# Two of four expert groups on 128 gathered token slots each, the groups ordered by size on the chip

**Trace summary.** How to read it: one execution, slowest core, us unless ns; L and a number is a source line. 1 busy time by engine, 2 the same in 40 slices (tenths; PEclk the granted TensorE clock), 3 DMA queues, 4 the chain that set the end, 5 groups by cost and what they waited for, 6 DMA issues and landing times. The chain is left out here.

```text
span 1531.5 us, 21156 instructions
## 1 busy us (share of the span) xinstructions
PE 1496.9 (98%) x8530; PEld 1282.8 (84%) x8530; DVE 1156.7 (76%) x1593; ACT 792.0 (52%) x1124; POOL 26.3 (2%) x31
## 2 busy tenths in 40 slices
PE   8997999999999999999999999999999999999998
PEld 6885988888888888878788888888888787888886
DVE  6797698888877977767678887778877676778654
ACT  7546564444455553556456554455534655465541
POOL 0021000000000000000000000000000000000000
PEclk9999999999999999999999999999999999999999
DMA  8123387777747787543237876677776333367550
GB/s 340 69 97 114 138 308 294 291 293 307 265 179 273 278 288 265 215 162 114 83 138 271 287 267 255 239 288 261 272 274 240 138 113 108 138 237 244 180 191 28
DMA packets 57008, 327.07 MB, mean 214 GB/s; under 512 B 6592, under 2 KB 6976, under 8 KB 27456
## 3 DMA queue, kind: packets, MB, share of 16 engines
q1 hardware_dynamic: 55440, 322.76, 57.3%
q10 hardware_dynamic: 1472, 2.97, 0.5%
HBM read 324.65 MB, written 1.05 MB: 213 GB/s over the span
## 5 line engine op out<-in xcount | busy, mean ns | idle before, releaser
L286 DVE TENSOR_TENSOR wlo<-raw,whi 128x2048 fp32r<-128x2048 f32 (+2 forms) x236 | 533.7, 2265 | 104.7 <-ACT whi L279 103.9
L279 ACT ACTIVATE whi<-raw 128x2048 fp32r<-128x2048 f32 (+2 forms) x236 | 445.8, 1895 | 150.6 <-PE ps L1541 141.8
L1306 PE MATMUL ps<-hreg_r,whi 128*128 128x512 f32 x1760 | 420.1, 391 | 0.8 <-DVE mix L1480 0.4
L1306 PEld LDWEIGHTS ps<-hreg_r,whi 128*128 128x128 f32 x1760 | 324.1, 188 | 64.6 <-issue 0.7
L1315 PEld LDWEIGHTS ps<-hreg_r,wlo 128*128 128x128 f32 x1760 | 225.4, 191 | 8.3
L1315 PE MATMUL ps<-hreg_r,wlo 128*128 128x256 f32 x1760 | 228.8, 283 | 0.0
L1474 ACT ACTIVATE mix<-ps 128x512 f32<-128x512 f32 x109 | 65.2, 598 | 277.5 <-PE ps L1315 277.5
L321 DVE CUSTOM_DVE_ANT_0 adaw<-adaw,crow,colp 128x1024 f32<-128x1024 f32 x144 | 182.6, 1279 | 23.4 <-DMA adaw<-in_wada 23.2
L1533 PE MATMUL ps<-whi,ireg_r 128*128 128x512 f32 x480 | 149.6, 392 | 1.1 <-ACT ireg_r L1434 1.1
L1537 PE MATMUL ps<-wlo,ireg_r 128*128 128x512 f32 x480 | 148.0, 389 | 0.0
L1541 PE MATMUL ps<-whi,ireg_r 128*128 128x512 f32 x480 | 147.9, 389 | 0.0
(11 more groups left out here) (357 smaller groups left out, 1653.6 us busy)
## 6 DMA issues: line engine op xcount, KB each, us to landing
raw<-in_wu SPq DMA_DIRECT2D x230, 1024.0 KB, 5.7
adaw<-in_wada SPq DMA_DIRECT2D x144, 512.0 KB, 5.0
raw<-in_wu SPq DMA_DIRECT2D x4, 568.0 KB, 5.7
raw<-in_wu SPq DMA_DIRECT2D x2, 544.0 KB, 5.4
x<-in_x SPq DMA_DIRECT2D x2, 512.0 KB, 4.4
out<-hreg SPq DMA_DIRECT2D x2, 512.0 KB, 2.7
crow<-in_c ACTq DMA_DIRECT2D x1, 512.0 KB, 7.7
greg<-in_cst ACTq DMA_DIRECT2D x1, 512.0 KB, 14.5
```

The costliest lines, as they stand in the source:

```text
L279: act.activation(self.whi[:, m, 0:width], self.raw[:, n % NRAW, 0:width], ACT.Copy).then_inc(*self.A.done("hi", n))
L286: dve.tensor_tensor(self.wlo[:, m, 0:width], self.raw[:, n % NRAW, 0:width], self.whi[:, m, 0:width].bitcast(F32), ALU.subtract).then_inc( ...
L1306: pe.matmul(self.ps[:, b, :], self.whi[:, m, c:c + 128], self.hboth[:, kt], start=kt == 0, stop=False)
```

**Old kernel.**

| | before |
|---|---|
| time, median of 3 runs (lowest to highest) | 1538.16 us (1534.58 to 1540.07) |
| span of the profiled execution | 1531.5 us |
| TensorE matmul busy | 1496.9 us, 98% |
| VectorE busy | 1156.7 us, 76% |
| ScalarE busy | 792.0 us, 52% |
| read from HBM | 324.65 MB, 213 GB/s over the span |
| loads of weight units, time from issue to landing | 5.7 us for 1024 KB |
| mean granted TensorE clock | 0.997 of full speed |

**Task.**

```python
T = t.shape[0]                                     # 256 tokens
glog = (t @ wg + bg)
g_onehot = one_hot(argmax(glog))                   # one of 4 groups per token
...
w_local = ...                                      # top 2 of the 4 experts of that group
gates = (g_onehot[:, :, None] * w_local[:, None, :]).reshape(T, 16) * p_group
for e in range(16):
    hid = silu(t @ w_gate[e]) * (t @ w_up[e])      # 1024 -> 256
    y = y + gates[:, e:e + 1] * (hid @ w_down[e])  # 256 -> 1024
```

**Change tried.** The first group (experts 0 to 3) and the largest of the other three (positions 12 to 15) are computed for all tokens as before. The two smaller groups (positions 4 to 7 and 8 to 11) are computed on 128 token slots each. TensorE counts the tokens of each group, VectorE ranks the groups and makes 0/1 matrices from tokens to slots, and TensorE gathers the normalised tokens through them (16 matmuls of 256 columns in f32), then scatters the sum of each small group back (16 matmuls of 512 columns). For a slot expert the slots are the stationary operand and 256 columns of weights the moving one; its product is then transposed (2 matmuls). SyncE reads the first unit of a ranked group from SBUF, and loads that group's units from a register's address. The table of `adaw` loads is changed too: 1.5 for each unit in part of the mixture of experts and none elsewhere in it (1.2 before), 1.26 and 1.9 in the feed-forward networks (0.98 and 1.55 before). The diff, cut to its core:

```diff
     for e in range(16):
         order += [(("moe", e), "a", 0, UW), (("moe", e), "b", 0, UW)]
-        if e:
-            order.append(("down", e - 1, 0, UW))
+        order += [("down", k, 0, UW) for k in downs_behind(e)]
     order.append(("down", 15, 0, UW))
 
...
         at = at + 1 if n and stage[n] == stage[n - 1] else 0
         left = next((k for k in range(NU - n) if stage[n + k] != stage[n]), NU - n)
-        if n >= 16 and at >= 3 and left > 4 and stage[n][0] != "m":
-            due += 120 if stage[n][0] == "moe" else 155 if ORDER[n][0][0] == "w2" else 98
+        if stage[n][0] == "moe":
+            due += 150 if 3 <= at < 10 or 33 <= at < 44 else 0
+        elif n >= 16 and at >= 3 and left > 4 and stage[n][0] != "m":
+            due += 190 if ORDER[n][0][0] == "w2" else 126
         out.append(min(144, due // 100))
...
+    def source(self, sp, n):
+
+        x = expert_unit(ORDER[n])
+        if x is None:
+            return self.io["wu"][PLAIN.index(n), :, 0:ORDER[n][3]]
+        e, part = x
+        if e < 4:
+            return self.io["wx"][3 * e + part]
+        s = e // 4 - 1
+        if s not in self.first_unit_of:
+            sp.wait_ge(*self.V("gid"))
+            self.first_unit_of[s] = sp.value_load(self.gidi[0:1, s:s + 1], min_val=12, max_val=36)
+        at = self.first_unit_of[s] + (3 * (e % 4) + part)
+        return self.io["wx"][bass.ds(at, 1)].rearrange("a p c -> (a p) c")
 
     def loads_at(self, sp, n):
...
@@ -1588,10 +1646,104 @@
             for t, b in ((0, 7), (1, 3)):
                 self.router_pe(pe, t, b)
 
-        self.first_pe(pe, ("moe", 0), MOE, router)
-        for e in range(1, 16):
+        def counts():
+
+            goh, all_ = self.frt(52, [128, 2, 4]), self.ones[:, 0:128]
+            pe.wait_ge(*V("goh"))
+            for t in range(2):
+                pe.matmul(ps[:, 5, 0:4], all_, goh[:, t, :], start=t == 0, stop=t == 1)
+            pe.matmul(ps[:, 5, 4:8], self.triu[:, 0, 0:128], goh[:, 0, :], start=True, stop=True)
+            for t in range(2):
+                mm = pe.matmul(ps[:, 5, 8:12], self.triu[:, t, 128:256], goh[:, t, :], start=t == 0, stop=t == 1)
+            mm.then_inc(*P.done("counts"))
...
+        def slot_gates():
+
+            pe.wait_ge(*V("sum", MOE, 3, "a"))
+            pe.wait_ge(*V("pick"))
+            for s in range(2):
+                for t in range(2):
+                    tr = pe.transpose(ps[:, 4, 256 * s + 128 * t:256 * s + 128 * t + 128], self.pick[:, t, 128 * s:128 * s + 128], self.ident)
+            tr.then_inc(*P.done("back"))
+            es = self.frt(70, [128, 2, 4, 4])
+            for s in range(2):
+                for t in range(2):
+                    mm = pe.matmul(ps[:, 5, 4 * s:4 * s + 4], self.pick[:, t, 128 * s:128 * s + 128], es[:, t, s + 1, :],
+                                   start=t == 0, stop=t == 1)
+            mm.then_inc(*P.done("sgate"))
+
+        def gather():
+
+            pe.wait_ge(*A("back"))
+            pe.wait_ge(*V("sgate"))
+            pe.wait_ge(*V("sum", MOE, 3, "b"))
+            for kp in range(4):
+                for k in range(2):
+                    kt = 2 * kp + k
+                    for t in range(2):
+                        mm = pe.matmul(ps[:, 4 + kp, 256 * k:256 * k + 256], self.x[:, t, 128 * kt:128 * kt + 128], self.pickn[:, t, :],
+                                       start=t == 0, stop=t == 1)
+                mm.then_inc(*P.done("gather", kp))
+
+        def slots_up(e, part):
+
+            n, m = UNIT[("moe", e), part, 0], UNIT[("moe", e), part, 0] % NSPL
+            o, cols = ps[:, self.slots_bank(e, part), 0:256], slice(128 * slot_of(e), 128 * slot_of(e) + 128)
+            if e == 4 and part == "a":
+                pe.wait_ge(*A("shi", 3))
+            for kt in range(8):
+                if e == 4 and part == "a" and kt % 2 == 0:
+                    pe.wait_ge(*V("slo", kt // 2))
+                if kt == 0:
+                    pe.wait_ge(*A("hi", n))
+                wh = self.whi[:, m, 256 * kt:256 * kt + 256]
+                pe.matmul(o, self.shi[:, kt, cols], wh, start=kt == 0, stop=False)
+                pe.matmul(o, self.slo[:, kt, cols], wh, start=False, stop=False)
+            pe.wait_ge(*V("lo", n))
+            for kt in range(8):
+                mm = pe.matmul(o, self.shi[:, kt, cols], self.wlo[:, m, 256 * kt:256 * kt + 256], start=False, stop=kt == 7)
+            mm.then_inc(*P.done("unit", n))
+
...
+        def slots_down(e):
+
+            n, s = UNIT["down", e, 0], slot_of(e)
+            m = n % NSPL
+            hi, lo = self.slots_hidden(e)
+            if e % 4 == 0:
+                for c in range(2):
+                    pe.wait_ge(*V("x first", s, c))
+            for c in range(2):
+                o = ps[:, 2 * s + c, :]
+                weights = lambda w, k: w[:, m, k * 1024 + c * 512:k * 1024 + c * 512 + 512]
+                if c == 0:
+                    pe.wait_ge(*A("hi", n))
+                    pe.wait_ge(*A("hid", MOE, e))
+                for k in range(2):
+                    pe.matmul(o, hi[:, k], weights(self.whi, k), start=e % 4 == 0 and k == 0, stop=False)
+                if c == 0:
+                    pe.wait_ge(*V("lo", n))
+                for k in range(2):
+                    pe.matmul(o, hi[:, k], weights(self.wlo, k), start=False, stop=False)
+                if c == 0:
+                    pe.wait_ge(*V("hlo2", MOE, e))
+                for k in range(2):
+                    mm = pe.matmul(o, lo[:, k], weights(self.whi, k), start=False, stop=e % 4 == 3 and k == 1)
+            mm.then_inc(*P.done("unit", n))
+
+        def scatter(s, t):
+
+            if t == 0:
+                pe.wait_ge(*A("sout", s))
+                pe.wait_ge(*V("sout", s))
+            for c in range(2):
+                for i in range(2):
+                    pe.matmul(ps[:, 2 * t + c, :], self.back[:, s, 128 * t:128 * t + 128],
+                              self.souts[s][:, i, 512 * c:512 * c + 512], start=s == 0 and i == 0, stop=False)
...
+        self.first_pe(pe, ("moe", 0), MOE, router, counts)
+        for e in range(1, 4):
             last = self.gate_pairs(e - 1)
-            self.up_pe(pe, ("moe", e), 0, MOE, e, None, A("gb", last[-1]) if last else None, e == 15)
+            self.up_pe(pe, ("moe", e), 0, MOE, e, None, A("gb", last[-1]) if last else V("counts") if e == 1 else None)
             if e == 1:
                 turned_gates()
                 self.moe_down_pe(pe, 0, (0,))
@@ -1599,10 +1751,29 @@
                 pe.wait_ge(*A("selr"))
             for p in self.gate_pairs(e):
                 gates(p, e)
-            if e == 1:
-                self.moe_down_pe(pe, 0, (1,))
-            elif e < 15:
-                self.moe_down_pe(pe, e - 1, (0, 1))
+            if e == 3:
+                slot_gates()
+            self.moe_down_pe(pe, e - 1, (1,) if e == 1 else (0, 1))
+        gather()
+        self.moe_down_pe(pe, 3, (0, 1))
+        for e in SPARSE:
+            slots_up(e, "a")
+            if e > 4:
+                self.turned_slots_pe(pe, e - 1)
+            slots_up(e, "b")
+            if e > 4:
+                slots_down(e - 1)
+        self.up_pe(pe, ("moe", 12), 0, MOE, 12, behind_slots=True)
+        slots_down(11)
+        scatter(0, 0)
+        self.up_pe(pe, ("moe", 13), 0, MOE, 13)
+        scatter(1, 0)
...
+    def turned_slots_pe(self, pe, e):
+
+        pe.wait_ge(*self.V("prd", MOE, e))
+        to = self.slots_turned(e)
+        for f in range(2):
+            tr = pe.transpose(to[:, 128 * f:128 * f + 128], self.prd[:, e % 2, 0, 128 * f:128 * f + 128], self.ident)
+        tr.then_inc(*self.P.done("turned slots", e))
+
+    def slots_hidden_act(self, act, e):
+
+        act.wait_ge(*self.P("turned slots", e))
+        act.wait_ge(*self.P("unit", UNIT["down", e - 2, 0]))
+        act.activation(self.slots_hidden(e)[0], self.slots_turned(e).rearrange("p (a b) -> p a b", a=2), ACT.Copy)\
+            .then_inc(*self.A.done("hid", MOE, e))
+
...
+        act.wait_ge(*P("back"))
+        act.activation(self.back.rearrange("p a b -> p (a b)"), self.ps[:, 4, :], ACT.Copy).then_inc(*A.done("back"))
+        self.hidden_act(act, MOE, 3, self.mhid_pair(3)[0], P("unit", UNIT["down", 1, 0]))
+        self.ahead_act(act, UNIT["down", 2, 0])
+        for kp in range(4):
+            act.wait_ge(*P("gather", kp))
+            for k in range(2):
+                kt = 2 * kp + k
+                ins = act.activation(self.shi[:, kt, :], self.ps[:, 4 + kp, 256 * k:256 * k + 256], ACT.Identity,
+                                     scale=self.col("ffng")[:, kt:kt + 1], bias=0.0)
+            ins.then_inc(*A.done("shi", kp))
+        self.ahead_act(act, UNIT["down", 3, 0])
+        for e in SPARSE:
+            self.ahead_act(act, UNIT[("moe", e), "a", 0])
+            act.wait_ge(*P("unit", UNIT[("moe", e), "a", 0]))
+            act.wait_ge(*V("prd", MOE, e - 2))
```

(202 more changed lines are left out.)

57 lines of the change are left out of this document (40 added, 17 removed).

**Predicted.** The prediction took TensorE to bound the experts before the change and weight loads to bound the slot experts after it. Its terms, 1538 - 56 + 18 + 2, gave 1502 us; it forecast 1500 us, 1480 to 1522.

**Effect.** Change in run time: -2.3%.

| | before | after |
|---|---|---|
| time, median | 1536.37 us (4 runs, 1534.03 to 1540.07) | 1500.82 us (4 runs, 1497.64 to 1504.62) |
| ratio, 95% interval | | 0.9773 (0.9747 to 0.9800) |
| span of the profiled execution | 1531.5 us | 1496.1 us |
| experts, from the first matmul of expert 0 to the feed-forward network behind them | 284.75 us | 235.53 us |

In the trace before, the experts start at 160.19 us and end at 444.94 us, and not at 172 and about 460.

The account below looks back on a forecast made before the run.

Parts of the forecast that it names:

- The limit of the slot experts: Eight slot experts: loads, not TensorE, become the limit at 9.4 to 10 us an expert, 77 us for eight, 56 saved.
- What the slots cost: Additions on TensorE's path in the experts: gather 7 us, scatter 3.8, some 7 of stalls; 18 us in all.
- The 7 us of stalls from counting and ranking: Where experts 1 to 3 begin: counting, ranking and slot matrices meet a VectorE already busy 23.86 of 24 us.
- The rows moved into the feed-forward networks: About 25 adaw rows move into the feed-forward networks, loads there rise from 277 to about 300 GB/s; cost 2 us.
- The feared slower end: Slot experts: four raw slots keep only 214 GB/s, 14.7 us an expert; exposed adaw passes add 30; 1570 us; slower: 0.05.

**Why the prediction came out.**

**Main cause.** The kernel is 36 us faster (1536.4 to 1500.8 us) because the eight experts that are computed for 128 gathered tokens each (the slot experts) need about half of TensorE's time, 8.7 us instead of 17.0, and TensorE sets the pace there. In the changed kernel TensorE is busy for all 64.15 us from the first gate matmul to the last up matmul of those experts; with their weight loads halved that stretch took 64.14 us. Of the 66 us that eight experts gave, gather, scatter and other additions took 17 back, and 13 more came back behind the experts.

**The limit of the slot experts: missed.** The prediction had loads as the limit, at 9.4 to 10 us an expert from the fastest rate seen before, 335 GB/s. They ran at 344 GB/s, which is 9.1 us an expert, and yet did not hold TensorE: in 64.15 us they moved 22 MB where eight experts need 25, and the difference had landed before the slots began. So the step took a steady rate for a stretch of only eight experts that starts with a stock. It makes up most of what the experts gave beyond the forecast: eight slot experts took 70 us where the prediction had 77, and before the change 136 us where it had 133. The limit was near, though: with a third of the gate and up products left out, the stretch fell only to 59.9 us, with ScalarE waiting 10.7 us for landed weights, and only with loads halved as well to 56.1. The Trainium skill ("DMA: Bandwidth & Descriptors", section "Where 436 GB/s comes from") puts the HBM limit of a core at about 358 GB/s, half of what two cores share. With one core in use, the slot stretches with full loads, 60 to 93 us long, ran at 340 to 350 GB/s, just below it; but 44 us of the one with a third of those products left out ran at 362, so over such a time it was no ceiling here.

**What the slots cost: right in sum, partly by other items.** The prediction allowed 18 us, and about 17 came (66 us saved on eight experts, 49.2 in the whole stage). The gather was allowed 7 us and took 6.7, the scatter 3.8 and took 3.7; its 3.82 us had been read from the duration of sixteen matmuls, which from start to start take 3.66. The 7 us of stalls from counting and ranking hardly came: TensorE's waits from expert 1 to the slots were 1.3 us in sum. With the small products for counts and slot gates, its way to the first slot expert grew by about 4 us beyond the gather and the down product that now comes ahead of it. Another 2.5 us is the longer wait at the end of the experts (3.5 us instead of 1.1), which was not among the items and comes with the new table. The 7 us had been read from VectorE's 23.86 busy us in the 24 from 196 to 220, the beginnings of experts 2 and 3; counting and ranking ran ahead of that, from 179.8 to 183.5 us, and from 176 to 196 us VectorE had been busy for only 12.17.

**The rows moved into the feed-forward networks: missed.** These rows are background work: loads of 512 KB for `adaw`, each with one VectorE pass. The prediction counted 2 us for moving about 25 of them out of the experts (the table moves 22), from average load rates. With the new table alone on the old experts the kernel took 1550.9 us against 1535.6; with the slots and the old table the networks were back at 189.4 to 189.8 us. So the table causes the loss there. By the trace, what counts is not the rate, which rose only from 258 to 266 GB/s over these networks to 277 to 281, but the order at the end of a stage: VectorE's last `adaw` passes wait for their loads, and the closing sums and the next norm stand behind them. TensorE waited 1.2, 2.3 and 1.2 us there in the changed kernel, 4.7 of the 6.5 us by which the three networks grew, and not at all before, though a pass waited 0.9 us for its load at one of these ends too. No run moved the last rows of a stage alone, so this mechanism is read from the order in the trace and not tested.

**The sum held since two errors cancelled.** The experts came out 11 us better than counted (49.2 us against 56 - 18 = 38), the stages behind them 11 us worse (13.3 against 2). That 1500.8 us were measured where 1500 had been forecast is luck, and no proof of the terms.

**The feared slower end.** The prediction's way to 1570 us was that four landing slots cannot keep the rate up and loads fall to 214 GB/s. The rate held: 344 GB/s with the new table, and 350 with the old one, which asks for 5.0 MB an expert. There it was the amount of work that hurt: the slots took 93.25 us and the kernel 1519 us, with VectorE busy for 82.97 of the 93.25 us and waiting for rows to land for 10.1. The new table avoids it by asking for next to no row there. So table and slots belong together: the slots with the old table save 16 us, the new table alone loses 15, both save 36.

**What stays open.** 6.8 of the 13.3 us lost behind the experts lie in the two mixers. In all seven traces a mixer took 161.2 to 161.9 us where the clock stayed at 2.4 GHz, and 163.9 to 165.4 where it fell to 1.2 GHz for a while. It fell with the new table (both mixers of the changed kernel, both with the table alone, the first with the slots' loads halved) and without it (the second mixer of the slots with the old table). It did not fall in either mixer of the two runs with a third of the slots' gate and up products left out, which have the new table. So the mixers' loss is the clock's, and neither part of the change could be shown to cause it. It may be chance in part: the mean clock of the kernel before went from 0.989 to 0.997 between its own executions, with spans from 1537.2 down to 1531.6 us, and the trace shown of it is one with 0.997.

**What to carry to other kernels.**

When work on the busiest engine is halved, price the next engines at once: here TensorE, loads and VectorE lay at 64, 60 and 56 us for the same stretch, so the next saving on any one of them alone brings little: a third of the gate and up products less on TensorE made the kernel no faster (1501.5 us against 1500.8). A background job that shares an engine which works in order should run out some units before a stage ends, because its last item, with its wait for a load, stands ahead of what the next stage needs; this follows from the order in the trace and was not tried here. And a stage of a few units can outrun a steady rate by what has already landed.

**What had not been expected of the hardware.**

In the first mixer of the changed kernel the clock fell with no idle time just ahead of it. Busy time by stretch:

```profile
691.60:695.10 3.50, 3.50 (x31) 3.33 (x29) 1.60 (x1) 0.60 (x1) 0.00 (x0) 1.00 0.24 37
695.10:698.50 3.40, 3.40 (x27) 2.59 (x27) 0.20 (x1) 0.00 (x0) 0.00 (x0) 1.00 0.64 270
698.50:701.90 3.40, 3.40 (x10) 2.63 (x9) 3.16 (x11) 1.72 (x8) 0.00 (x0) 0.50 0.00 0
```

TensorE was busy all through the 6.9 us ahead of 698.50, in part with small matmuls (16 of 32 columns, 8 with one row), and the clock was then granted at 0.50, 1.2 GHz, for 3.4 us. In the kernel before, the same instructions kept the full clock:

```profile
742.20:745.60 3.40, 3.40 (x25) 2.51 (x24) 0.85 (x2) 0.00 (x0) 0.00 (x0) 1.00 0.46 188
745.60:749.00 3.40, 2.58 (x15) 1.96 (x13) 3.16 (x12) 2.07 (x10) 0.00 (x0) 1.00 0.00 0
```

The gather's price is the other surprise: 16 products of 128x128 by 256 columns in plain f32 stand as 32 matmuls and took 6.7 us, 0.42 us a product, where the same shape with both operands rounded takes 0.12 us (24 of them in the 2.9 us of a gate above).
